# The exponentials ahead of taking out the transposed probabilities in each attention step, with other orders moved in the feed-forward stage

**Profile.** The page is one execution under the profiler, slowest core; times in us unless marked ns, Lnnn a source line. Parts: engine busy times, 40 slices in busy tenths (PEclk is TensorE's granted clock), DMA queues, the critical chain, the costliest instruction groups (busy, mean ns, idle before and its releaser), DMA issues.

```text
span 1766.2 us, 21154 instructions
## 1 busy us (share of the span) xinstructions
PE 1738.2 (98%) x8280; PEld 1425.7 (81%) x8280; DVE 1203.3 (68%) x1331; ACT 789.2 (45%) x1015; POOL 468.8 (27%) x201
## 2 busy tenths in 40 slices
PE   8999999999999999999999999999999999999998
PEld 5778888878787788888888888877888888888787
DVE  6454677849899787887764576745576767676534
ACT  5332222245435455455442433423266666666622
POOL 3457555364000000000154345121321211201151
PEclk9999999999999999999999999999999999999999
DMA  5233222145311222222364355412210111102232
GB/s 182 108 108 115 77 84 84 37 141 169 119 72 50 94 72 84 92 76 84 127 228 145 108 196 184 155 48 72 96 64 26 37 48 36 47 13 84 78 131 96
DMA packets 60588, 170.80 MB, mean 97 GB/s; under 512 B 7760, under 2 KB 10192, under 8 KB 60496
## 3 DMA queue, kind: packets, MB, share of 16 engines
q1 hardware_dynamic: 43216, 122.24, 21.0%
q10 hardware_dynamic: 17280, 47.30, 7.1%
HBM read 131.24 MB, written 38.27 MB: 96 GB/s over the span
## 4 chain that ended last, share of the span: by engine, by line
PE 87%; DVE 6%; ACT 4%; DMA 2%; issue 1%; POOL 0%; ACTq 0%; DVEq 0%; SPq 0%
PE psum L731 21%; PE psum L1036 16%; PE psum L1049 14%; PE psum L770 5%; PE psum L1175 5%; PE psum L1200 5%; PE psum L1102 4%; PE psum L1209 4%; PE psum L1189 3%; PE psum L926 2%; DVE ptl L2482 2%; PE psum L752 1%; ACT pth L1819 1%; PE psum L1127 1%; PE psum L1309 1%
## 5 line engine op out<-in xcount | busy, mean ns | idle before, releaser
L642 POOL TENSOR_TENSOR wl<-wstage,wh 128x1024 fp32r<-128x1024 f32 x90 | 230.0, 2558 | 225.6 <-ACT wh L1336 193.4
L637 POOL TENSOR_TENSOR wh<-wstage,ones 128x1024 fp32r<-128x1024 f32 x43 | 103.1, 2397 | 462.8 <-PE psum L1175 299.0
L642 POOL TENSOR_TENSOR wx<-wstage,wx 128x1024 fp32r<-128x1024 f32 x25 | 61.8, 2471 | 496.7 <-ACT wx L1336 496.7
L731 PE MATMUL psum<-hh,wh 128*128 128x512 f32 x544 | 174.3, 402 | 0.0
L731 PE MATMUL psum<-hl,wh 128*128 128x512 f32 x544 | 168.0, 390 | 0.0
L731 PE MATMUL psum<-hh,wl 128*128 128x512 f32 x544 | 167.7, 389 | 0.0
L2208 DVE SCALAR_TENSOR_TENSOR cc<-uu,col,cc 128x1023 f32<-128x1023 f32 x88 | 114.9, 1306 | 48.7 <-ACT cc L1552 47.1
L731 PEld LDWEIGHTS psum<-hh,wh 128*128 128x128 f32 x544 | 100.2, 188 | 26.4 <-issue 5.6
L731 PEld LDWEIGHTS psum<-hh,wl 128*128 128x128 f32 x544 | 102.1, 188 | 21.8
L731 PEld LDWEIGHTS psum<-hl,wh 128*128 128x128 f32 x544 | 102.1, 188 | 21.6
L2482 DVE TENSOR_TENSOR ptl<-psum,pth 128x1024 fp32r<-128x1024 f32 x64 | 78.4, 1225 | 57.6 <-ACT pth L1819 57.5
(11 more groups left out here) (388 smaller groups left out, 4465.3 us busy)
## 6 DMA issues: line engine op xcount, KB each, us to landing
wstage<-w_units SPq DMA_DIRECT2D x161, 512.0 KB, 3.7
acts<-cc ACTq DMA_DIRECT2D x22, 512.0 KB, 2.6
hhf<-acts SPq DMA_DIRECT2D x27, 256.0 KB, 4.0
mix<-spill ACTq DMA_DIRECT2D x12, 512.0 KB, 2.6
resid<-yo SPq DMA_DIRECT2D x24, 256.0 KB, 2.1
hlf<-acts SPq DMA_DIRECT2D x17, 256.0 KB, 4.1
kq<-mix SPq DMA_DIRECT2D x16, 256.0 KB, 4.0
rstd<-gates ACTq DMA_DIRECT2D x16, 256.0 KB, 2.9
```

What stands on the lines that cost most here:

```text
L637: pool.tensor_tensor(high, stage(u), ones[:, :].unsqueeze(1).to_broadcast([P, 8, P]), ALU.mult).then_inc(w_high, 1)
L642: pool.tensor_tensor(low, stage(u), high.bitcast(F32), ALU.subtract).then_inc(w_split, 1)
L731: mm = pe.matmul(out[:, t], w[:, wslot, b, :], x[part][:, xk, t], start=start and n == 0, stop=stop and n == 2)
```

**Old kernel.**

- median of 3 runs: 1767.93 us (1766.99 to 1768.1)
- the profiled execution, its own time: 1768.07 us
- its span in the profile: 1766.2 us
- TensorE busy: 1738.2 us, 98%
- VectorE busy: 1203.3 us, 68%
- ScalarE busy: 789.2 us, 45%
- GpSimd busy: 468.8 us, 27%
- chain that ended last: PE 87%, DVE 6%, ACT 4%, DMA 2%, issue 1%

**Task.**

```python
def conv_mlp(h, w_up, conv_w, w_down):
    u = dwconv3(h @ w_up, conv_w)
    gate, val = jnp.split(u, 2, axis=-1)
    return (jax.nn.silu(gate) * val) @ w_down

def mla_mixer(h, w_in, q_norm, w_uq, kv_norm, w_ukv, w_out):
...
    def attend(blk):
        qn, qp = blk
        s = (jnp.einsum('bqhd,bkhd->bhqk', qn, k_nope)
             + jnp.einsum('bqhr,bkr->bhqk', qp, k_pe))
        p = jax.nn.softmax(s.astype(jnp.float32) * scale, axis=-1).astype(v.dtype)
        return jnp.einsum('bhqk,bkhd->bqhd', p, v)
...
    return (o * jax.nn.silu(gate)) @ w_out
```

**Patch.** In the attention ScalarE's `exponents` of block n moves ahead of `turned` of block n-2 (and of `head_high` in the last pair), and VectorE's `inverse_sum` moves ahead of the low parts of the step's second group of pieces. In the feed-forward VectorE takes part C11 of tile SP after C22 instead of before it, forms the gated product of tile SP-1 after three low parts, and on both engines the operands P1 and P2 of the next tile are split earlier within the tiles SP+1 and SP+2. In the output projection of the first mixer one high part of a weight goes behind two output tiles. No instruction is added or removed.

```diff
--- before.py
+++ after.py
@@ -59,6 +59,7 @@
 SW_UNITS.insert(8, SW_UNITS.pop(6))
 SW_TAKEN = [(q + back, part) for q in range(SP, FT + 1) for back, part in ((-1, "C22"), (-1, "C12"), (0, "C11"))
             if SP <= q + back < FT]
+SW_TAKEN[0:2] = [(SP, "C22"), (SP, "C11")]
 SW_MADE = ("T1", "T3", "B11", "B21", "T2", "T4", "B22")
 SW_RIGHT = {"P1": "B11", "P2": "B21", "P3": "B22", "P4": "T4", "P5": "T1", "P6": "T2", "P7": "T3"}
 
@@ -1510,9 +1511,9 @@
             weight_high(U_OUT + 9)
             out_tile(0, 5)
             weight_high(U_OUT + 10)
-            weight_high(U_OUT + 11)
             out_tile(0, 6)
             out_tile(0, 7)
+            weight_high(U_OUT + 11)
             weight_high(U_OUT + 12)
             out_tile(1, 0)
             half_roots(0, 1, 1)
@@ -1671,10 +1672,12 @@
                 product_high(q, "P3")
                 if early:
                     snap(q, 1)
+                    product_high(q + 1, "P1")
+                    product_high(q + 1, "P2")
                 sw_centre(q - 1, 0)
                 if not early:
                     snap(q, 1)
-                if q + 1 < FT:
+                if q + 1 < FT and not early:
                     product_high(q + 1, "P1")
                     product_high(q + 1, "P2")
                 ff_silu(q - 1)
@@ -1852,6 +1855,7 @@
                             normalise(*before, 7)
                         for todo_piece in pieces(pair, par, n, 0, last):
                             piece(*todo_piece, pair, par)
+                        exponents(pair, par, n)
                         if n >= 2:
                             turned(pair, par, n - 2)
                         elif not (first and par == 0):
@@ -1862,7 +1866,6 @@
                             act.wait_ge(piece_done, 3 * PAIR + len(AHEAD) + 1 + [p[2] for p in PIECES[0]].index("V3"))
                         if last and (par, n) in HEAD_AT:
                             head_high(HEAD_AT.index((par, n)))
-                        exponents(pair, par, n)
                         for todo_piece in pieces(pair, par, n, 1, last):
                             piece(*todo_piece, pair, par)
                         if n == 3:
@@ -2325,16 +2328,17 @@
             projected(SP - 1, 1)
             right_low("B22", 0, 1)
             taps(SP - 1, 0, 0)
-            taken_part(SP, "C11")
             product_low(SP, "P3")
             taps(SP - 1, 1, 1)
             for q in range(SP + 1, FT):
                 taken_part(q - 1, "C22")
                 if q == SP + 1:
+                    taken_part(SP, "C11")
                     left_sums(SP + 1)
-                    gated_unit(SP - 1)
                 for kind in ("P6", "P5", "P7"):
                     product_low(q, kind)
+                if q == SP + 1:
+                    gated_unit(SP - 1)
                 if q < SP + 3:
                     product_low(q, "P4")
                 taps(q - 1, 1, 0)
@@ -2342,9 +2346,13 @@
                     product_low(q, "P4")
                 taken_part(q - 1, "C12")
                 product_low(q, "P3")
+                early = q < SP + 3
+                if early:
+                    product_low(q + 1, "P1")
+                    product_low(q + 1, "P2")
                 taps(q - 1, 0, 1)
                 taken_part(q, "C11")
-                if q + 1 < FT:
+                if q + 1 < FT and not early:
                     product_low(q + 1, "P1")
                     product_low(q + 1, "P2")
                 gated_unit(q - 1)
@@ -2567,11 +2575,11 @@
                             turned(pair, par, n - 2)
                         elif not (first and par == 0):
                             turned(*before, n + 6)
-                        for todo_piece in pieces(pair, par, n, 1, last):
-                            piece(*todo_piece, pair, par)
                         if last and (par, n) in HEAD_AT:
                             head_low(HEAD_AT.index((par, n)))
                         inverse_sum(pair, par, n)
+                        for todo_piece in pieces(pair, par, n, 1, last):
+                            piece(*todo_piece, pair, par)
                         if par == 0 and n in (1, 5):
                             second_low(pair, n // 4)
```

**Effect.** Run time went up by 1.1%.

The kernel after the change takes 1786.72 us in the median of five runs (1785.29 to 1787.66) against 1767.93 us before (five runs, 1766.23 to 1769.22): a ratio of 1.011 with a 95% interval of 1.0099 to 1.0122, so 18.8 us slower. The prediction said 1779.0 us, 11 us slower; the measured time lies just inside the upper end of its range (1769 to 1787).

The account below looks back on a forecast made before the run. TensorE, busy 98% of the span, was taken to bound the kernel. 1767.9 + 16 (attention) - 3 (feed-forward), output projection zero, gave about 1780, said as 1779.0 us because slack may absorb part; 8 in 10 between 1769.0 and 1787.0.

Parts of the forecast that it names:

- The loop: Attention, steps with little TensorE work: a loop through ScalarE and VectorE sets the pace, about 3.45 us before, 5.0 after.
- seven changes of heads: Attention, steps 7 and 0: 3.2 us for each of four changes to an odd head, 1.4 for three even.
- The cap on the gain: Attention: TensorE waits almost only at the change of heads, so an earlier exponential wins back at most about 5 us.
- The value product: Step 2 of an odd head: no projection stands ahead of it and it already waits; it loses 1.5 to 2 us more.
- The last head: Attention's end: no loss of its own was forecast, only 1 us less for the filler of the last pair.
- the longer steps have room: Attention, steps other than the short ones: the later take-out was forecast to add nothing there.
- The feed-forward: Waits for split operands, 3.6 us in 3, and a 0.9 us wait beside them: 3 us taken back by reordering.

**Why the prediction was right in its direction and short in its size.**

The prediction was that the kernel gets slower because ScalarE takes the transposed probabilities out of PSUM only after the step's exponential. That is the main cause, and the runs show it: with this move alone on the old kernel the time is 1787.3 us, as slow as with all moves (1786.7 us), and with all the other moves and this one undone it is 1766.3 us against 1766.6 us before.

**The loop was named rightly.** The prediction held that where a step has little work for TensorE, ScalarE and VectorE set the pace. It put such a step at about 3.45 us before (take-out, low part, inverse, normalising) and about 5.0 us after (maxima, exponential, take-out, low part). Before the change the transposes of such a step start 3.44 us after the previous ones, with it 4.74 us. It gave 1.4 us for each of seven changes of heads, and 1.26 to 1.37 us were measured, 9.1 us in all. With the new order in step 7 of each head and nowhere else the kernel took 1775.9 us, and the attention grew by 9.4 us.

**The cap on the gain held.** The prediction said that an earlier exponential had at most about 5 us to win back, since TensorE waited so little in the attention. Nothing was won: with the new order in 35 long steps alone the time was 1767.3 us, the same as before within 0.12%.

**The value product was priced too high.** The prediction added 1.5 to 2 us for it in step 2 of each of four odd heads, counting the exponential and a 0.6 us copy in full as delay of the take-out. The delay was 1.04, 0.87, 0.98 and 0.42 us, 3.3 us in all instead of about 7. In three of the four the take-out started 1.1 us after the end of the transposes instead of at once, which is one exponential; the copy cost nothing more, since it ran while TensorE was still transposing, as it had before. In two of them the value product had waited already (0.40 and 0.25 us before, 1.27 us after), so not even the whole exponential came on top. In the last head the exponential started 0.35 us ahead of the transposes' end.

**The last head was priced the wrong way.** This is the step that failed. The prediction took 1 us off for the filler products of the last pair of heads and held that "the longer steps have room", so it had the last head pay nothing beyond the change of heads ahead of it and its share of the value product. But the last head has no next head to project for, and its steps are short. Three of them grew by 1.33, 1.36 and 1.37 us, the loop's price each time, and with 0.7 us behind it this is 4.7 us. Another 1.65 us came in its step 1 from the clock: after the wait of 2.54 us ahead of the transposes of step 0 the granted clock fell to 0.50, and TensorE worked without a gap, only slower. So the last head cost 6.4 us where the prediction had -1. That the longer wait does not always bring this with it is seen with the new order in step 7 of each head alone: the wait there was 2.55 us, the clock stayed at 1.00, and the next step lost nothing. Together with 0.9 us in the opening this is more than the value product was over: 20.1 us in the attention against 16 forecast.

**The feed-forward gave back almost nothing.** The prediction took 3 of 4.5 us of waits back. This is the second term that failed: the attention started only 0.5 us earlier, at 1287.46 instead of 1287.96 us. Between 566 and 590 us, around its longest wait there, TensorE's waits went from 4.12 to 3.89 us. The 2.05 us wait for split operands became one of 2.12 us for ScalarE's snapshot of a product, which stands behind an activation that now starts at 582.65 instead of 579.96 us. With the two operands of the next tile not split early, and the other moves kept, the waits were 5.42 us: the other moves lose 1.3 us, and the early splits win 1.5 us. Traces in which the clock held put the whole stage at 329.3 us with the old orders (one trace) and 328.9 to 329.1 us with the new (three).

**What was not the cause.** ScalarE's longest new idle time stands before the normalising, which waits for VectorE's inverse (27.4 us before, 77.1 us after). With the inverse moved ahead of the low part that wait fell to 0.5 us, and the kernel still took 1784.9 us, 18 us above before; TensorE's transposes waited 17.8 us for the low parts, against 17.9 us in the changed kernel. The attention did get 1.9 us shorter (496.5 against 498.4 us). About half of this, 1.0 us, lies in step 2 of the odd heads, where the value product waits; what released it there was not taken apart. Moving the maxima was not tried.

The miss in size thus has three parts: attention +4 us (last head and opening short by 8, value product over by 4), feed-forward +2.5 us, and 2 us dropped on the way, since 1767.9 + 16 - 3 is 1780.9 and not the 1779 that was said. The direction was no luck; that the excess on the value product covered half of what the last head lacked was luck.

**What to carry to other kernels.**

When an operation moves ahead of another on an in-order engine, draw the loop with its inputs: here the move put 1.4 us of maxima and bias and 1.1 us of exponential in front of a take-out that had stood behind 1.15 us of normalising, 1.3 us more. Price the loop step by step against what TensorE has to do in that step, and look above all at the steps with the least of it: the changes of heads, and the last round, which prepares nothing. A new wait of TensorE can cost more than its own length, if the clock falls behind it. An idle time that grows on another engine's list is no cause until it stands on the chain; one run that removes it settles that.

**What the runs showed of the hardware that was not expected.**

The same wait in the feed-forward has two prices. Before the change TensorE waits 2.05 us up to 581.40 us, and the granted clock then falls for some microseconds. In the kernel with only the exponentials moved, whose feed-forward is the same code, the wait is 2.06 us and the clock stays. A stretch after the wait, before the change, then with only the exponentials moved (the granted clock is the number behind POOL's):

```profile
584.00:586.00 2.00, 2.00 (x6) 1.51 (x6) 2.00 (x4) 1.44 (x3) 0.00 (x0) 0.50 0.00 0
```

```profile
584.00:586.00 2.00, 2.00 (x10) 1.67 (x9) 2.00 (x5) 1.65 (x4) 0.00 (x0) 1.00 0.55 227
```

0.50 is the lower level, 1.2 GHz, and 1.00 the upper, 2.4 GHz; at 0.50 six matmuls start in 2 us, at 1.00 ten. The feed-forward from the first half-size product to the first down product took 331.0 us before and 329.3 us with the same code and the clock held. The same holds in the last head of the attention: after a wait of 2.54 us the clock fell, and the next step took 1.65 us more; it fell too, with 1.6 and 1.5 us more in that step, with the exponentials alone moved (2.54 us) and with the inverse moved (2.49 us); after 2.55 us, with the new order in step 7 alone, it stayed. What decides between the two was not found. So 1.7 us of the distance between two executions can be this alone, and a difference of 0.1% read from one trace each is none until the clock of the stretch has been compared. The Trainium skill, TensorE: Matmul & The Clock Gate, Part 1, says that the gate has two levels, as these traces show it. It also says that how many matmuls run at the lower one at a kernel's start varies from run to run of one kernel; here the variation stands in the middle of the kernel.
